# A hybrid RG-LRU and sparse-attention layer in fp32 on one core: the prologue rearranged (loads, modulation sums, turning and rounding of x, a third pair of weight buffers)

## The chip, the cores and the metric

The kernel runs on one NeuronCore of a Trainium2 chip. The metric is the device time of one execution in microseconds, and lower is better. Three runs of the kernel before were timed: 1127.08, 1128.11 and 1128.51 us, median 1128.11.

## The reference

One layer (DEPTH is 1) over a prompt of 1024 positions and a sample of 64 positions, D_MODEL 1024, all in float32:

```python
mod = silu(c) @ w_mod + b_mod                      # c: one vector for the prompt, one for the sample
shift, scale, gate = split(mod, 3)
h = rms_norm(x, g_norm) * (1 + scale) + shift
u = h @ w_in                                       # 1024 x 5192
xa, za, q, k, v, zb, iq, ik, iw = split(u, ...)
ya = rms_norm(rg_lru(causal_conv(xa))) * silu(za)
yb = rms_norm(top_k_attention(q, k, v, scores from iq, ik, iw)) * silu(zb)
y  = rms_norm(x + gate * (concat(ya, yb) @ w_out), g_final)
```

The change touches only what comes before and at the very start of `h @ w_in`: the norm of x, the modulation, h, and the first five blocks of output columns (`ik` with `iw`, and the four blocks of `iq`).

## The kernel before

All products with weights are done in a split form: a weight tile w is rounded to fp32r (`w_hi`, by ScalarE) and the rest of it is kept (`w_lo = w - w_hi`, by GpSimd); h is split likewise into `h_hi` and `h_lo`. `split3` (L564 to L568) issues three matmuls per 128 rows of the contraction: w_hi with h_hi, w_hi with h_lo, w_lo with h_hi. Columns of h are positions: 1028 for the prompt (with four of padding) and 64 for the sample, 1092 in all, cut in three chunks of 364 (`all_cols`) for PSUM.

The order of the work is written out by hand, engine by engine, with semaphores; the parts run on every engine in the order in which they stand.

**Loads (SyncE, L588 to L622).** The two vectors c, then w_mod for shift and scale in eight blocks of 256 columns (`load_mod`, 1 MB each): blocks 0 and 1, eleven loads of small vectors into `vrows`, x in tiles 0 to 3 (128 positions each, 512 KB), w_mod block 2, x tiles 4 to 8, w_mod blocks 3 to 7, then w_in for `ik` (72 columns) and for the first block of `iq`. `load_w` has two slots in `w_raw`; a load from the third on waits until GpSimd has split the block that lay in its slot.

**Modulation.** TensorE does six of the eight blocks (`mod_part`, L1428: silu(c) is the stationary side with two columns, 256 columns of w_mod move, eight matmuls, each of which the trace shows as two). VectorE copies each result, two rows of 256, to `mod_rows` (`read_mod`, L1822) and TensorE turns it into columns (L1479). VectorE does blocks 3 and 4 together (L1866 to L1876): w_mod times silu(c) as a per-partition scalar, added up over the eight k in `mod_acc`, 512 columns wide, for each of the two c; TensorE then adds up over the partitions with a column of ones (L1474). VectorE adds the bias and forms `shiftscale` (L1881, L1884).

**x.** ScalarE squares each tile as it lands and sums (`square_x`, L1035). VectorE makes 1/rms with a root from ScalarE between (`inv_rms`, L1804), once for tiles 0 to 3 and once for tiles 4 to 8, and writes for each tile a diagonal matrix with it (`diag_x`, L1828). TensorE turns and scales the tile in one by multiplying with that matrix (`turn_x`, L1440, eight matmuls per tile, two entries each in the trace), and ScalarE copies the result from PSUM to `x_t` (`read_turned`, L1048). A turn takes two of six PSUM banks, so that of tile i waits until tile i - 3 is read.

**TensorE's order:** block 0, the vectors turned (L1457, VectorE copies them to `vec` first of all its work, L1801), block 1, tiles 0 to 3, block 2, tiles 4 to 8, blocks 5, 6, 7, the sums of VectorE's blocks, the turns of the six others, then the projections.

**h.** For each of the eight k (128 channels) VectorE writes h over `x_t` (L1897, two instructions, since prompt and sample have other scalars), ScalarE rounds it to `h_hi` (L1085), and the rest `h_lo` is made by VectorE (L1893), for k = 2 and 5 by GpSimd (`POOL_LOW`, L895).

**First projections (L1499 to L1513).** k is outside: as soon as a k of h is split, its products for `ik` (j = 0, 72 columns wide) and the first block of `iq` (j = 1) are done, in six PSUM banks. Between the two VectorE has computed the decay constants (`soft`, L1843 to L1864) ahead of its modulation sums. Then TensorE turns the cached and the new index keys (L1518, L1527, with a copy by ScalarE between), and does blocks j = 2, 3, 4 of `iq` (`project`, L1482). Block 2 uses the slots of block 0, so it can be split (ScalarE L1104, GpSimd L888) only when the last product of j = 0 is done. VectorE meanwhile makes the operands of the index scores (L1910 to L1932). The index scores, the selection, the recurrence, the attention and the output follow; nothing in them is changed.

Memory matters at one point: `x_in`, where x lands, is free once x is turned, and `h_hi` and `h_lo` lie over `w_mod_raw`.

## Time and profile before

| | |
|---|---|
| Median of three runs | 1128.11 us |
| The profiled execution | 1130.15 us |
| Its span in the profile | 1128.3 us |
| TensorE busy | 1039.0 us, 92% of the span |
| VectorE busy | 864.4 us, 77% |
| ScalarE, GpSimd busy | 494.7 us, 392.2 us |
| Mean granted TensorE clock | 0.973 of full speed |

The profile is one execution with every instruction's start and end. The profiled execution lies 2.04 us above the median of the runs, and 1.85 us of its time lies outside the span. A matmul's end is modelled, and matmuls overlap, so the time one costs in a stream is the distance between starts, not the mean duration; VectorE's and ScalarE's instructions overlap too, by about 0.08 us. The granted clock is the share of full speed that TensorE had in a stretch. The chain is the sequence of work, each piece released by the one before it, that ends last.

### The profile page before, as it was taken

How to read it: one execution, taken by the hardware profiler on the slowest of the kernel's cores; microseconds unless marked ns; L12 is line 12 of the kernel's file. 1: busy time of each engine (PE TensorE's matmuls, PEld its weight loads, DVE VectorE, ACT ScalarE, POOL GpSimd, SP SyncE). 2: the span in 40 equal slices, each digit the busy share in tenths (PEclk: the TensorE clock that was granted, in tenths of full speed). 3: DMA queues.
4: the chain of work that ended last, by engine and by line, in shares of the span. 5: the costliest groups of instructions: out<-in, count | busy, mean ns of one | idle time of the engine just before them, and what ended most of it. 6: DMA issues, size and time to landing. Idle time of an engine off the chain costs nothing.

```text
span 1128.3 us, 16568 instructions
## 1 busy us (share of the span) xinstructions
PE 1039.0 (92%) x5914; PEld 931.5 (83%) x5914; DVE 864.4 (77%) x1643; ACT 494.7 (44%) x827; POOL 392.2 (35%) x247
## 2 busy tenths in 40 slices
PE   5989888999989998989899996899999999999996
PEld 3679666999989998989899995778878878888873
DVE  1578899999998899999999996677667656444344
ACT  4442565211223676765556324556555534111111
POOL 0223665221112444554545571233331332212120
PEclk9989999999999998989999998999999999999998
DMA  9613010232341022222113632243322336132221
GB/s 298 191 43 80 6 40 1 77 115 77 97 135 47 19 80 80 80 80 74 48 39 97 212 105 71 72 108 94 95 57 66 94 94 232 55 114 94 84 66 56
DMA packets 128281, 100.78 MB, mean 89 GB/s; under 512 B 12177, under 2 KB 119201, under 8 KB 128225
## 3 DMA queue, kind: packets, MB, share of 16 engines
...
q8 instruction: 34, 0.56, 0.2%
q14 instruction: 23, 0.18, 0.0%
...
## 4 chain that ended last, share of the span: by engine, by line
PE 55%; DVE 25%; issue 14%; ACT 4%; DMA 1%; SPq 1%; POOL 1%; DVEq 0%; ACTq 0%
PE ps L566 15%; PE ps L568 15%; PE ps L567 15%; DVE scores L1994 6%; PE ps L1715 5%; DVE best L1990 4%; DVE y_a L2043 3%; DVE hidden L2038 2%; DVE conv L2016 2%; DVE scores L1954 2%; PE ps L1450 2%; PE ps L1435 1%; DVE mult L2033 1%; DVE mult L2024 1%; DMA x_in<-in_x_prompt 1%
## 5 line engine op out<-in xcount | busy, mean ns | idle before, releaser
L566 PE MATMUL ps<-h_hi,w_hi 128*128 128x364 f32 (+3 forms) x984 | 323.8, 329 | 5.1 <-DVE h_lo L1893 4.1
L567 PE MATMUL ps<-h_lo,w_hi 128*128 128x364 f32 (+3 forms) x984 | 322.8, 328 | 0.0
L568 PE MATMUL ps<-h_hi,w_lo 128*128 128x364 f32 (+3 forms) x984 | 322.5, 328 | 0.0
L888 POOL TENSOR_TENSOR w_lo<-w_raw,w_hi 128x1024 fp32r<-128x1024 f32 (+1 forms) x41 | 107.1, 2613 | 316.9 <-ACT w_hi L1079 316.9
L566 PEld LDWEIGHTS ps<-h_hi,w_hi 128*128 128x128 f32 (+1 forms) x984 | 186.4, 189 | 6.8 <-issue 4.2
L567 PEld LDWEIGHTS ps<-h_lo,w_hi 128*128 128x128 f32 (+1 forms) x984 | 186.5, 190 | 1.2
L568 PEld LDWEIGHTS ps<-h_hi,w_lo 128*128 128x128 f32 (+1 forms) x984 | 186.4, 189 | 0.7
L1994 DVE MATCH_REPLACE8 scores<-best,scores 128x512 f32<-128x512 f32 (+6 forms) x204 | 172.3, 858 | 0.0
L1990 DVE MAX8 best<-scores 128x8 f32<-128x512 f32 (+6 forms) x204 | 162.8, 860 | 1.8
L998 POOL TENSOR_TENSOR y_lo<-y_raw,y_hi 128x1024 fp32r<-128x1024 f32 (+1 forms) x18 | 41.3, 2295 | 142.2 <-ACT y_hi L1352 142.2
L2169 DVE TENSOR_TENSOR pt_lo<-ps,pt_hi 128x512 fp32r<-128x512 f32 (+2 forms) x82 | 53.6, 656 | 45.1 <-ACT pt_hi L1370 44.6
L1095 ACT ACTIVATE stage<-ps 128x364 f32<-128x364 f32 (+3 forms) x66 | 28.7, 461 | 130.7 <-PE ps L568 121.9
L1370 ACT ACTIVATE pt_hi<-ps 128x512 fp32r<-128x512 f32 (+2 forms) x82 | 46.4, 568 | 54.6 <-PE ps L1715 54.5
L970 POOL TENSOR_TENSOR q_lo<-q_raw,q_hi 128x512 fp32r<-128x512 f32 (+1 forms) x18 | 21.9, 1218 | 131.9 <-ACT q_hi L1280 131.9
L2216 DVE SCALAR_TENSOR_TENSOR acc<-ps,rstd,acc 128x1024 f32<-128x1024 f32 (+1 forms) x9 | 11.5, 1283 | 70.8 <-PE ps L568 70.8
L1079 ACT ACTIVATE w_hi<-w_raw 128x1024 fp32r<-128x1024 f32 (+1 forms) x41 | 43.1, 1052 | 49.4 <-PE ps L568 36.7
L1954 DVE SCALAR_TENSOR_TENSOR scores<-relu,iw,scores 128x384 f32<-128x384 f32 (+3 forms) x63 | 58.2, 968 | 3.7 <-ACT relu L1134 3.2
L566 PE MATMUL ps<-woa_hi,y_hi 128*128 128x512 f32 (+1 forms) x144 | 56.5, 392 | 1.6 <-DVE acc L2132 1.6
L566 PE MATMUL ps<-wob_hi,y_hi 128*128 128x512 f32 (+1 forms) x144 | 57.0, 396 | 0.0
L568 PE MATMUL ps<-wob_hi,y_lo 128*128 128x512 f32 (+1 forms) x144 | 56.9, 395 | 0.0
L567 PE MATMUL ps<-wob_lo,y_hi 128*128 128x512 f32 (+1 forms) x144 | 56.8, 395 | 0.0
L567 PE MATMUL ps<-woa_lo,y_hi 128*128 128x512 f32 (+1 forms) x144 | 56.1, 390 | 0.0
...
## 6 DMA issues: line engine op xcount, KB each, us to landing
...
```

What stands on the lines that cost most here:

```text
L566: nc.tensor.matmul(out, w_part_hi, x_hi, start=first, stop=False)
L567: nc.tensor.matmul(out, w_part_hi, x_lo, start=False, stop=False)
L568: return nc.tensor.matmul(out, w_part_lo, x_hi, start=False, stop=last)
L888: pool.tensor_tensor(w_lo[:, slot, :, 0:width], w_raw[:, slot, :, 0:width], f32(w_hi[:, slot, :, 0:width]), ALU.subtract).then_inc(w_lo_do ...
L998: pool.tensor_tensor(y_lo[:, e % 2, :, 0:rows_], y_raw[:, e % 2, :, 0:rows_], f32(y_hi[:, e % 2, :, 0:rows_]), ALU.subtract).then_inc(y_lo ...
L1079: nc.scalar.activation(w_hi[:, slot, :, 0:width], w_raw[:, slot, :, 0:width], ACT.Copy).then_inc(w_hi_done, 1)
L1370: nc.scalar.activation(pt_hi[0:kr, n % 2, 0:GROUP * rows_], ps[0:kr, 4 + n % 2, 0:GROUP * rows_], ACT.Copy).then_inc(pt_hi_done, 1)
L1715: x = nc.tensor.matmul(ps[0:kr, 4 + n % 2, rows_ * h:rows_ * (h + 1)], probs_of(u)[0:rows_, P * t:P * t + kr], diag_of(u)[0:rows_, 0:rows_ ...
L1954: x = V.scalar_tensor_tensor(out, relu[0:rows_, v % 3, 0:n], iw[0:rows_, i, h:h + 1], out, ALU.mult, ALU.add)
L1990: V.max(w[i][1], w[i][0]).then_inc(select, 1)
L1994: V.match_replace(w[i][0], w[i][1], w[i][0], TAKEN).then_inc(select, 1)
L2169: V.tensor_tensor(pt_lo[0:kr, n % 2, 0:GROUP * rows_], ps[0:kr, 4 + n % 2, 0:GROUP * rows_], f32(pt_hi[0:kr, n % 2, 0:GROUP * rows_]), ALU ...
```

## The change

The loads come in another order: w_mod block 2 goes ahead of the small vectors, and blocks 3 and 4 stand between x tiles 3 and 4. VectorE sums four blocks (0, 2, 4, 5), each by itself and 256 columns wide, spread between its other work; TensorE does blocks 1, 3, 6, 7, in the order block 1, vectors, tiles 0 to 3, block 3, tiles 4 to 8, sums of blocks 0, 2, 4, turns of 1 and 3, blocks 6 and 7, sum of 5, turns of 6 and 7. VectorE scales x in place (`scale_x`, 128 x 1024 per tile), and the turn becomes a plain transpose against the identity. ScalarE forms and rounds h in one instruction from `x_t` (Identity with a scale and a bias per partition), while VectorE writes the unrounded h to `h_raw`, which lies where `h_lo` does. The first k is cut in chunks, and TensorE may start with the first. The block j = 2 gets buffers of its own (`w_third_hi`, `w_third_lo`, in the freed `x_in`), is rounded by ScalarE after k = 4 and its rest made by GpSimd after the rest of h for k = 5; its load no longer stands behind the wait for all of h on SyncE. The decay constants move behind h on VectorE.

```diff
--- before.py
+++ after.py
 MOD_CHUNKS = 8
 MOD_CH = 2 * D // MOD_CHUNKS
-DVE_CHUNKS = (3, 4)
-PE_CHUNKS = tuple(m for m in range(MOD_CHUNKS) if m not in DVE_CHUNKS)
-DVE_COLS = slice(MOD_CH * DVE_CHUNKS[0], MOD_CH * (DVE_CHUNKS[-1] + 1))
+DVE_CHUNKS = (0, 2, 4, 5)
+PE_CHUNKS = (1, 3, 6, 7)
+def mod_bank(n):
+    return 3 if n == len(PE_CHUNKS) - 1 else 6
...
     zh = Zone(zone_h)
     h_hi = zh.take("h_hi", [P, KT, TP], F32R)
+    h_raw = at("h_raw", [P, KT, TP], F32, zh.end)
     h_lo = zh.take("h_lo", [P, KT, TP], F32R)
     z = Zone(zone_scores)
-    x_diags = z.take("x_diags", [P, NT, P], F32)
     mod_rows = z.take("mod_rows", [P, 2 * D], F32)
-    mod_acc = z.take("mod_acc", [P, 2, MOD_CH * len(DVE_CHUNKS)], F32)
+    mod_acc = z.take("mod_acc", [P, len(DVE_CHUNKS), 2, MOD_CH], F32)
...
+    w_third_hi = at("w_third_hi", [P, KT, P], F32R, zone_x + 6 * nbytes([P, TP], F32))
+    w_third_lo = at("w_third_lo", [P, KT, P], F32R, zone_x + 7 * nbytes([P, TP], F32))
...
             load_mod(0)
             load_mod(1)
+            load_mod(2)
...
                 if i == 3:
-                    load_mod(2)
-            for m in range(3, MOD_CHUNKS):
+                    load_mod(3)
+                    load_mod(4)
+            for m in range(5, MOD_CHUNKS):
                 load_mod(m)
             load_w(0, IK, 72)
             for m in range(4):
                 load_w(J_IQ + m, IQ + P * m)
-                if m == 0:
+                if m == 1:
...
             for k in POOL_LOW:
+                pool.wait_ge(h_full, k + 1)
                 pool.wait_ge(h_hi_done, k + 1)
-                pool.tensor_tensor(h_lo[:, k, :], x_t[:, k, :], f32(h_hi[:, k, :]), ALU.subtract).then_inc(h_lo_pool, 1)
-            for j in range(2, J_Q + 2):
+                pool.tensor_tensor(h_lo[:, k, :], h_raw[:, k, :], f32(h_hi[:, k, :]), ALU.subtract).then_inc(h_lo_pool, 1)
+            pool.wait_ge(w_hi_done, J_IQ + 2)
+            pool.tensor_tensor(w_third_lo[:, :, :], w_raw[:, 0, :, :], f32(w_third_hi[:, :, :]),
+                               ALU.subtract).then_inc(w_lo_done, 1)
+            for j in range(3, J_Q + 2):
                 split_w(j, j % 2)
...
             split_w(0, 1, None, 72)
             split_w(1, 1)
+            def round_h(k, b, cols):
+                return nc.scalar.activation(h_hi[:, k, cols], x_t[:, k, cols], ACT.Identity,
+                                            bias=mod[:, k, b:b + 1], scale=shiftscale[:, k, b:b + 1])
+            act.wait_ge(mod_step, 2)
+            act.wait_ge(xt_read, NT)
+            round_h(0, 0, all_cols(0)).then_inc(h_first_hi, 1)
+            round_h(0, 0, all_cols(1)).then_inc(h_first_hi, 1)
             for k in range(KT):
-                act.wait_ge(h_full, 2 * k + 2)
-                nc.scalar.activation(h_hi[:, k, :], x_t[:, k, :], ACT.Copy).then_inc(h_hi_done, 1)
+                round_h(k, 0, slice(0 if k else 2 * CH, S0))
+                round_h(k, 1, slice(S0, TP)).then_inc(h_hi_done, 1)
+                if k == 4:
+                    act.wait_ge(w_landed[0], 2 * 16)
+                    nc.scalar.activation(w_third_hi[:, :, :], w_raw[:, 0, :, :], ACT.Copy).then_inc(w_hi_done, 1)
...
             read_set(0, stage[:, 0, :], ACT.Copy, 72)
-            split_w(0, 2, 3)
...
                 pe.wait_ge(wmod_in[m], 16)
                 n = PE_CHUNKS.index(m)
-                if n >= 2:
-                    pe.wait_ge(mod_rows_done, n - 1)
+                if n == len(PE_CHUNKS) - 1:
+                    pe.wait_ge(xt_read, NT - 1)
+                elif n >= 1:
+                    pe.wait_ge(mod_rows_done, n)
                 for k in range(KT):
-                    x = nc.tensor.matmul(ps[0:2, 6 + n % 2, 0:MOD_CH], silc[:, k, :],
+                    x = nc.tensor.matmul(ps[0:2, mod_bank(n), 0:MOD_CH], silc[:, k, :],
                                          w_mod_raw[:, k, MOD_CH * m:MOD_CH * (m + 1)],
                                          start=(k == 0), stop=(k == KT - 1))
                 x.then_inc(mod_chunk, 1)
             def turn_x(i):
                 n = tile_at(i)[1]
-                pe.wait_ge(x_diag, i + 1)
+                pe.wait_ge(x_scaled, i + 1)
...
                 for k in range(KT):
                     b = 2 * (i % 3) + k // 4
-                    x = nc.tensor.matmul(ps[:, b, P * (k % 4):P * (k % 4) + n], x_in[0:n, i, P * k:P * (k + 1)],
-                                         x_diags[0:n, i, 0:n], start=True, stop=True)
+                    x = nc.tensor.transpose(ps[:, b, P * (k % 4):P * (k % 4) + n], x_in[0:n, i, P * k:P * (k + 1)],
+                                            ident[0:n, 0:n])
                 x.then_inc(xt_ready, 1)
-            mod_part(0)
+            def sum_chunk(m):
+                n = DVE_CHUNKS.index(m)
+                pe.wait_ge(mod_acc_step, 2 * KT * (n + 1))
+                for q in range(MOD_CH // P):
+                    for b in range(2):
+                        c = 448 + 2 * (MOD_CH // P * m + q) + b
+                        x = nc.tensor.matmul(ps[:, 7, c:c + 1], mod_acc[:, n, b, P * q:P * (q + 1)], ones[:, 0:1],
+                                             start=True, stop=True)
+                return x
+            def turn_chunk(m):
+                pe.wait_ge(mod_rows_done, PE_CHUNKS.index(m) + 1)
+                for q in range(MOD_CH // P * m, MOD_CH // P * (m + 1)):
+                    x = nc.tensor.transpose(ps[:, 7, 448 + 2 * q:450 + 2 * q], mod_rows[0:2, P * q:P * (q + 1)],
+                                            ident[0:2, 0:2])
+                return x
+            mod_part(PE_CHUNKS[0])
             pe.wait_ge(const_done, 3)
...
-            mod_part(1)
             for i in EARLY_TILES:
                 turn_x(i)
-            mod_part(2)
+            mod_part(PE_CHUNKS[1])
             for i in LATE_TILES:
                 turn_x(i)
-            for m in PE_CHUNKS[3:]:
-                mod_part(m)
-            pe.wait_ge(xt_read, NT)
-            pe.wait_ge(mod_acc_step, 2 * KT)
-            dve_blocks = range(DVE_COLS.start // P, DVE_COLS.stop // P)
-            for m in dve_blocks:
-                for b in range(2):
-                    cols = slice(P * m - DVE_COLS.start, P * (m + 1) - DVE_COLS.start)
-                    nc.tensor.matmul(ps[:, 0, 2 * m + b:2 * m + b + 1], mod_acc[:, b, cols], ones[:, 0:1],
-                                     start=True, stop=True)
-            pe.wait_ge(mod_rows_done, len(PE_CHUNKS))
-            for m in (m for m in range(16) if m not in dve_blocks):
-                x = nc.tensor.transpose(ps[:, 0, 2 * m:2 * m + 2], mod_rows[0:2, P * m:P * (m + 1)], ident[0:2, 0:2])
-            x.then_inc(mod_ready, 1)
-            def project(j, s, slot, width=P, first=False, chunk=all_cols):
+            for m in DVE_CHUNKS[:3]:
+                sum_chunk(m)
+            for m in PE_CHUNKS[:2]:
+                turn_chunk(m)
+            mod_part(PE_CHUNKS[2])
+            mod_part(PE_CHUNKS[3])
+            sum_chunk(DVE_CHUNKS[3])
+            turn_chunk(PE_CHUNKS[2])
+            turn_chunk(PE_CHUNKS[3]).then_inc(mod_ready, 1)
+            def project(j, s, slot, width=P, first=False, chunk=all_cols, third=False):
                 pe.wait_ge(w_lo_done, j + 1)
+                hi, lo = (w_third_hi, w_third_lo) if third else (w_hi[:, slot, :, 0:width], w_lo[:, slot, :, 0:width])
                 for c in range(NCH):
                     if not first:
                     cols = chunk(c)
                     out = ps[0:width, 3 * project.parity + c, 0:cols.stop - cols.start]
                     for k in range(KT):
-                        x = split3(k, w_hi[:, slot, k, 0:width], w_lo[:, slot, k, 0:width],
+                        x = split3(k, hi[:, k, :], lo[:, k, :],
                                    h_hi[:, k, cols], h_lo[:, k, cols], out, k == 0, k == KT - 1)
                     x.then_inc(set_ready, 1)
                 project.parity = 1 - project.parity
...
             for k in range(KT):
                 if k in POOL_LOW:
                     pe.wait_ge(h_lo_pool, POOL_LOW.index(k) + 1)
-                else:
+                elif k:
                     pe.wait_ge(h_lo_done, k + 1 - sum(q < k for q in POOL_LOW))
                 for j in range(2):
                     width = (72, P)[j]
                     for c in range(NCH):
+                        if k == 0 and j == 0:
+                            pe.wait_ge(h_first_lo if c < NCH - 1 else h_lo_done, c + 1 if c < NCH - 1 else 1)
                         cols = (all_cols, index_cols)[j](c)
                         x = split3(k, w_hi[:, j, k, 0:width], w_lo[:, j, k, 0:width], h_hi[:, k, cols], h_lo[:, k, cols],
                                    ps[0:width, 3 * j + c, 0:cols.stop - cols.start], k == 0, k == KT - 1)
...
-                project(j, j, j % 2, chunk=index_cols)
+                project(j, j, j % 2, chunk=index_cols, third=m == 1)
...
             def read_mod(m):
                 n = PE_CHUNKS.index(m)
                 dve.wait_ge(mod_chunk, n + 1)
-                V.tensor_copy(mod_rows[0:2, MOD_CH * m:MOD_CH * (m + 1)], ps[0:2, 6 + n % 2, 0:MOD_CH]).then_inc(mod_rows_done, 1)
-            def diag_x(i):
-                V.tensor_scalar(x_diags[:, i, :], ident[:, :], rstd[:, 0, i:i + 1], None, ALU.mult).then_inc(x_diag, 1)
+                V.tensor_copy(mod_rows[0:2, MOD_CH * m:MOD_CH * (m + 1)], ps[0:2, mod_bank(n), 0:MOD_CH]).then_inc(mod_rows_done, 1)
+            def scale_x(i):
+                x = x_in[0:tile_at(i)[1], i, :]
+                V.tensor_scalar(x, x, rstd[0:tile_at(i)[1], 0, i:i + 1], None, ALU.mult).then_inc(x_scaled, 1)
+            def sum_mod(m):
+                n = DVE_CHUNKS.index(m)
+                dve.wait_ge(wmod_in[m], 16)
+                for k in range(KT):
+                    src = w_mod_raw[:, k, MOD_CH * m:MOD_CH * (m + 1)]
+                    for b in range(2):
+                        out = mod_acc[:, n, b, :]
+                        if k == 0:
+                            x = V.tensor_scalar(out, src, silc[:, k, b:b + 1], None, ALU.mult)
+                        else:
+                            dve.wait_ge(mod_acc_step, 2 * KT * n + 2 * k + b - 1)
+                            x = V.scalar_tensor_tensor(out, src, silc[:, k, b:b + 1], out, ALU.mult, ALU.add)
+                        x.then_inc(mod_acc_step, 1)
             dve.wait_ge(const_done, 3)
-            read_mod(0)
-            read_mod(1)
+            dve.wait_ge(silc_done, 1)
+            sum_mod(DVE_CHUNKS[0])
+            read_mod(PE_CHUNKS[0])
+            sum_mod(DVE_CHUNKS[1])
             dve.wait_ge(sq_done, len(EARLY_TILES))
             inv_rms(0, ssq[:, 0, :], rstd[:, 0, :], P, slice(0, len(EARLY_TILES)))
             for i in EARLY_TILES:
-                diag_x(i)
+                scale_x(i)
+            sum_mod(DVE_CHUNKS[2])
             dve.wait_ge(sq_done, NT)
             inv_rms(1, ssq[:, 0, :], rstd[:, 0, :], P, slice(len(EARLY_TILES), NT))
             for i in LATE_TILES:
-                diag_x(i)
-            read_mod(2)
+                scale_x(i)
+            read_mod(PE_CHUNKS[1])
+            sum_mod(DVE_CHUNKS[3])
+            read_mod(PE_CHUNKS[2])
+            read_mod(PE_CHUNKS[3])
+            dve.wait_ge(mod_ready, 1)
+            V.tensor_tensor(mod[:, :, :], ps[:, 7, 448:480].rearrange("p (m b) -> p m b", b=2),
+                            vec[:, 0:16].unsqueeze(2).broadcast_to([P, 16, 2]), ALU.add).then_inc(mod_step, 1)
+            dve.wait_ge(mod_step, 1)
...
+            dve.wait_ge(mod_step, 2)
+            dve.wait_ge(xt_read, NT)
+            dve.wait_ge(const_done, 3)
+            def full_h(k, b, cols):
+                return V.tensor_scalar(h_raw[:, k, cols], x_t[:, k, cols], shiftscale[:, k, b:b + 1],
+                                       mod[:, k, b:b + 1], ALU.mult, ALU.add)
+            def h_low(k, cols=slice(0, TP)):
+                return V.tensor_tensor(h_lo[:, k, cols], h_raw[:, k, cols], f32(h_hi[:, k, cols]), ALU.subtract)
+            full_h(0, 0, all_cols(0)).then_inc(h_first_full, 1)
+            full_h(0, 0, all_cols(1)).then_inc(h_first_full, 1)
+            full_h(0, 0, slice(2 * CH, S0))
+            full_h(0, 1, slice(S0, TP)).then_inc(h_full, 1)
+            for c in range(NCH - 1):
+                dve.wait_ge(h_first_full, c + 1)
+                dve.wait_ge(h_first_hi, c + 1)
+                h_low(0, all_cols(c)).then_inc(h_first_lo, 1)
+            dve.wait_ge(h_full, 1)
+            dve.wait_ge(h_hi_done, 1)
+            h_low(0, all_cols(NCH - 1)).then_inc(h_lo_done, 1)
+            for k in range(1, KT):
+                full_h(k, 0, slice(0, S0))
+                full_h(k, 1, slice(S0, TP)).then_inc(h_full, 1)
+                if k not in POOL_LOW:
+                    dve.wait_ge(h_full, k + 1)
+                    dve.wait_ge(h_hi_done, k + 1)
+                    h_low(k).then_inc(h_lo_done, 1)
...
```

## Rows read from the trace of the kernel before

**Rows 1.** The page, busy time: us, share of the span, instructions.
```profile
PE 1039.0 (92%) x5914; PEld 931.5 (83%) x5914; DVE 864.4 (77%) x1643; ACT 494.7 (44%) x827; POOL 392.2 (35%) x247
```

**Rows 2.** The chain that ended last, 0 to 160 us: start, us, what.
```profile
9.27 7.87 DMA x_in<-in_x_prompt
...
21.21 9.04 PE ps L1450 x64
...
33.79 9.27 PE ps L1450 x80
43.06 10.45 PE ps L1435 x48
53.51 1.88 PE ps L1474 x16
55.39 0.84 PE ps L1479 x12
```

**Rows 3.** Timeline, 0 to 62 us: start, us, engine, line, form, count, idle before.
```profile
7.38 5.80 PE L1435 MATMUL ps<-w_mod_raw,silc 128*2 128x256 f32 x16 [7.38 <-DMA w_mod_raw<-in_w_mod]
...
13.64 0.31 DVE L1801 COPY vec<-ps 128x144 f32<-128x144 f32 x1 [12.74 <-PE ps L1458]
...
19.86 0.18 DVE L1810 RECIPROCAL rstd<-norm_q 128x4 f32<-128x4 f32 x1 [1.35 <-ACT norm_q L1046]
...
20.87 0.88 DVE L1828 TENSOR_SCALAR x_diags<-ident,rstd 128x128 f32<-128x128 f32 x4
...
38.23 9.36 DVE L1874 SCALAR_TENSOR_TENSOR mod_acc<-w_mod_raw,silc,mod_acc 128x512 f32<-128x512 f32 x14
...
44.18 0.68 ACT L1079 ACTIVATE w_hi<-w_raw 128x576 fp32r<-128x576 f32 x1 [0.48 <-DMA w_raw<-in_w_in]
...
56.69 1.99 DVE L1897 TENSOR_SCALAR x_t<-x_t,shiftscale,mod 128x1028 f32<-128x1028 f32 x4
...
60.35 0.55 PE L566 MATMUL ps<-h_hi,w_hi 128*72 128x364 f32 x1 [4.13 <-DVE h_lo L1893]
```

**Rows 4.** The tile mod_acc: count, duration ns min/median/max, first and last start.
```profile
L1874 DVE SCALAR_TENSOR_TENSOR mod_acc<-w_mod_raw,silc,mod_acc x14: 743/744/745, 38.2 to 46.8; 128x512 f32<-128x512 f32 x14
```

**Rows 5.** Timeline of TensorE, the turned cache of k (a stream of transposes).
```profile
659.63 1.04 PE L1640 MATMUL ps<-ident,cache_k_rows 128*128 128x128 f32 x8
```

**Rows 6.** Groups by form, ScalarE whole kernel, VectorE 0 to 125 us: busy us, mean ns.
```profile
L1217 ACT ACTIVATE conv<-padded,conv_cols 128x1092 f32<-128x1092 f32 x8 | 10.4, 1304 | 0.3
...
L1893 DVE TENSOR_TENSOR h_lo<-x_t,h_hi 128x1092 fp32r<-128x1092 f32 x6 | 7.7, 1292 | 0.7 <-ACT h_hi L1085 0.7
```

**Rows 7.** Timeline, 60 to 66 us, VectorE and GpSimd.
```profile
62.27 4.21 DVE L1897 TENSOR_SCALAR x_t<-x_t,shiftscale,mod 128x1028 f32<-128x1028 f32 x4
62.38 3.10 POOL L895 TENSOR_TENSOR h_lo<-x_t,h_hi 128x1092 fp32r<-128x1092 f32 x1 [11.24 <-ACT h_hi L1085]
```

**Rows 8.** Timeline, 82 to 86 us, TensorE, GpSimd and VectorE.
```profile
82.83 0.60 PE L1518 MATMUL ps<-ident,cache_ik 128*64 128x128 f32 x4
...
83.37 2.34 POOL L888 TENSOR_TENSOR w_lo<-w_raw,w_hi 128x1024 fp32r<-128x1024 f32 x1 [10.07 <-ACT w_hi L1079]
...
83.47 2.79 DVE L1910 CAST ik_hi<-stage 64x1024 fp32r<-64x1024 f32 x1 [6.43 <-PE ps L1518]
...
84.31 0.47 PE L1527 MATMUL ps<-ident,stage 72*128 72x72 f32 x4 [0.56 <-ACT ikw_rows L1107]
...
85.77 0.40 PE L566 MATMUL ps<-h_hi,w_hi 128*128 128x280 f32 x1 [0.99 <-POOL w_lo L888]
```

**Rows 9.** Windows: us, busy PE PEld DVE ACT POOL, clock, DMA; last row PE alone.
```profile
54.00:60.40 6.40, 2.27 (x26) 2.20 (x26) 3.84 (x8) 2.12 (x2) 0.00 (x0) 0.67 0.00 0
60.40:70.00 9.60, 9.60 (x57) 8.67 (x58) 9.36 (x11) 4.24 (x4) 3.10 (x1) 0.86 0.00 0
...
86.00:100.00 14.00, 14.00 (x98) 14.00 (x98) 13.50 (x19) 3.13 (x6) 4.98 (x2) 0.88 0.39 96
...
297.00:298.00 1.00, 0.18 (x2) 1.00 0.33 135
```

41 lines of the change are left out of this document (7 added, 34 removed).

## The prediction

> **What bounds the kernel now.** I read the page first: TensorE is busy for 92% of the span [rows 1], so time is won only where it stands idle, runs at the low clock, or does what can be left out. Then the chain of the first 160 us [rows 2]. The reader should see that the prologue is TensorE's from 21.2 us on without a break: tiles 0 to 3 turned, block 2, tiles 4 to 8 (9.27 us for 80 matmuls), blocks 5 to 7 (10.45, so 3.48 a block), sums, turns. Ahead of that stands x tile 3, landing at 17.14. The timeline [rows 3] gives the marks: VectorE has the modulation complete at 56.69 (mark M) and TensorE's first product starts 3.66 us later, at 60.35. Its first eight steps end at 82.83 [rows 8]: 22.5 us, of which about 2.7 at the start are at half clock, 1.2 of 2.4 GHz (0.86 granted over 9.6 us, twice the missing 0.14 [rows 9]), so 2.65 a step and 3.9 for the first. Then come small turns, and at 85.77 block j = 2, after 0.99 us of waiting for GpSimd's w_lo [rows 8]. From there to 115 us TensorE does not wait, and what follows starts when its products are done, so I let a shift of 85.77 pass to the end one for one.
>
> A difference of 0.2% is 2.26 us, about what a measurement of this kernel can tell from no change.
>
> **Loads.** From 17.14 [rows 2] to 44.18 [rows 3] the six last w_mod blocks, five x tiles and 288 KB of w_in land, 8.95 MB in 27.0 us: 331 GB/s, or 3.2 us a block. Block 0 lands at 7.38 as before, block 1 at about 10.5, the vectors 3.2 us later than before, x tile 3 at 20.3. The last blocks end where they did, near 43.5.
>
> **VectorE's chain becomes the bound.** Its first work is the copy of the vectors, behind TensorE's transposes, behind block 1 at the low clock: 10.5 + 5.8 for the block [rows 3] + 0.5 = 16.8, so it is free at 17.2 where it was at 13.95.
> - One block's sum: 14 multiply-adds of 256 columns and two cheap products. At 512 columns they start 0.663 us apart ((9.36 - 0.74)/13) [rows 3, 4]. Pure scaling gives 0.33; the slope from 1292 ns at 1092 columns [rows 6] to 744 at 512 gives 0.95 ns a column, so 0.42. I take 0.40, near the slope, since a fixed part is plain in both: 14 x 0.40, plus 0.27 each for two single-source products (0.20 apart at 128 columns [rows 3]), 6.1 us. Bounds 5.1 and 6.4.
> - A tile scaled in place: 1024 columns; the pairs of 1028 and 64 take 1.0 (from 56.69) [rows 3], so 0.67.
> - 1/rms: 1.0 us after the root (19.86 to 20.87) [rows 3], 0.5 before.
>
> Added up: 17.2, block 0 to 23.3, a copy 0.3, block 2 to 29.7, 1/rms to 31.2, four tiles to 33.9, block 4 to 40.0. The second root stands on ScalarE behind five squares and four copies of turned tiles, 1.0 to 1.2 each by their width beside [rows 6], which began when the first root was through at 30, so it comes at 41.3; 1/rms is done at 42.5 and tile 4 scaled at 43.3. Before, the turning of tile 4 began at 33.8 [rows 2]. That is the cost of the change: 9.5 us later at this point. Neither x (tile 8 lands near 34) nor the DMA limits it.
>
> **TensorE from tile 4.** A transpose costs 0.11 ((1.04 - 0.27)/7) [rows 5] where two passes cost 0.23 [rows 2]: 0.9 a tile, five tiles to 47.8. Sums of three blocks: 16 passes took 1.88 [rows 2], here 24, 2.8, to 50.6. Four turns of rows, 0.3 (12 in 0.84 [rows 2]). Blocks 6 and 7, 7.0, to 57.9. Last sum and turns 1.2, to 59.1; then the two small VectorE instructions, 0.46 as before, M at 59.6. From tile 4 on TensorE needs 15.8 us where it needed 22.4, but it starts 9.5 later: **M is 2.9 us later**. With the bounds of the multiply-add (three blocks are on this path) between nothing and 3.8 later; the early blocks and tiles are covered, since TensorE waits from 17 to 32.
>
> **From M to the first product.** VectorE writes four pieces of h (364, 364, 300, 64): 1.3 us by the pair of 1.0 and two more fixed parts; ScalarE's first piece runs beside it. The row of the same form, Identity with two operands per partition, costs 1304 ns for 1092 [rows 6]; with a third of the columns about 0.7. Then a third of the subtraction of 1.29 [rows 6], 0.5. The first product starts 1.95 after M instead of 3.66: 1.7 won.
>
> **But GpSimd takes it back.** A rest of h on GpSimd takes 3.10, and VectorE's instructions beside it stand (four took 4.21 where four take 1.99) [rows 7, 3]. The order on VectorE: k = 0 done at M + 2.8, k = 1 at 5.1, h of k = 2 at 6.05, GpSimd's rest at 9.2. TensorE wants k = 2 at 1.95 + 3.9 + 2.65 = 8.5: 0.7 to 0.8 lost. VectorE goes on with k = 3 and 4, k = 5 is GpSimd's until 17.2, just in time. Then GpSimd makes the rest of the third weights, 2.34 alone [rows 8], and in [rows 8] the VectorE instruction beside it ran 2.79. Here it is the rest for k = 6 that stands: ready at 21.05 where TensorE wants it at 19.95, 1.1 lost. (Were VectorE first each time, GpSimd would take its turn before k = 7, with about the same loss, unless it came last of all: none.) Eight steps end at M + 26.4; before it was 26.14. **0.3 lost**, bounds 1.7 won and 1.0 lost. A clock that is high at the start wins nothing here, k = 2 being bound by GpSimd. ScalarE needs 1.5 per k and is ahead. The moved decay constants, 16 tiny instructions at the 0.2 of the five steps of 1/rms [rows 3], take 3.3 us behind the last rest and end beside TensorE's last step, so they cost nothing; if that cover is gone the keys start up to 1 us later, beside block j = 2. SyncE loads the third block before the wait for h, so it has landed; the cached index keys are still behind that wait and land (2.3 us) just before they are used.
>
> **After the eight steps.** The third pair takes away the wait of 0.99 (the turns end at 84.78, block j = 2 starts at 85.77) [rows 8]: **1.0 won**. Behind it the clock was low: 0.88 granted over 14 us [rows 9], so about 3.4 us at half speed and 1.6 lost. At 297 us the clock held over a gap of 1.12 us with transposes ahead of it [rows 9]. The gap here shrinks to about 0.6, so I take it that it holds: **1.6 won**, bound nothing.
>
> **Sum.** 2.9 + 0.3 - 1.0 - 1.6 = +0.6 us on the profiled execution's 1130.15. That execution lies 2.0 above the median of the runs; on the median it gives 1128.7.
>
> **The rivals.**
> - *Faster: the multiply-adds are cheap and the rests don't collide.* By pure scaling M is about level; with no GpSimd losses the eight steps win 1.7, and 2.6 are won after them: down to -4, with half of each -3, so 1125. For it: only 9.5 us of delay at tile 4 stand against 6.6 saved behind it, and three separate gains follow. Against: the fixed part of an instruction [rows 4, 6]. Chance 0.27.
> - *Slower: the clock falls while tiles 4 to 8 are turned.* From 43 to 51 us TensorE would do transposes and one-column sums only; before, after 2.8 us of such sums and turns, the clock fell (0.67 granted from 54 to 60.4, so low from about 56.2 [rows 9]). If it falls near tile 6, some 20 transposes cost twice 0.11 and block 6 costs 5.8 instead of 3.48 [rows 3]: with the sums slower too, +5 to +6 us, 1134. It decides if the clock is not full when block 6 starts. Against: before, it held through the sums themselves. Chance 0.13. The Trainium skill, TensorE: Matmul & The Clock Gate, Part 4 on the transpose mode, says that transposes do not count as activity for the clock; by that rule this rival would be the result. The full clock at 297 us after 0.9 us of transposes speaks mildly against it, and no row shows a longer stretch.
> - *Slower by the forecast's own chain*, with the dearer ends (0.42 a multiply-add, or a second collision, or a clock that falls at the gap all the same): +2.5 to +3.5, 1131. Chance 0.18.
>
> The forecast itself, within 0.2%: 0.42. The range takes in the faster rival's full price and most of the slow clock's: 1124.5 to 1134. The likeliest case's own range is 1126 to 1130.3. Faster by over 0.2%: 0.27; slower by over 0.2%: 0.31.
>
> **What would show it.** In the changed kernel's timeline: the multiply-adds 0.40 apart; VectorE without idle time from 17 to 40 us; TensorE idle for some 15 us until 32; tile 4 turned from 43 on; M at 59.6; the first product 1.95 later; a wait for GpSimd at k = 2 and for VectorE at k = 6; no wait at j = 2 and a full clock behind it. A start of block j = 2 near 88 (M + 28.4) confirms the sum; it was 85.77, and what the clock gives back comes after it. An M before 58 or a low clock at block 6 would show it wrong.

## The result, and the profile after

The changed kernel takes 1134.58 us, median of four runs (1130.57 to 1135.24), against 1128.31 for the kernel before beside it: ratio 1.004, 95% interval 1.0024 to 1.0057. Twelve more runs of it in the experiments gave 1133.69 (1132.08 to 1137.10), ratio 1.0042 (1.0024 to 1.006). It is slower by 0.4%, which is more than the 0.2% of no change. The median of the first four lies 0.58 us above the range of the forecast; its ratio on the 1128.11 us that the forecast started from gives 1132.6, inside the range.

The profiled execution was the fastest of the four: 1130.57 us, span 1128.8. Against [rows 1], TensorE is busy for 14.5 us less and VectorE for 16.2 us more:

```profile
PE 1024.5 (91%) x5822; PEld 917.8 (81%) x5822; DVE 880.6 (78%) x1693; ACT 497.1 (44%) x837; POOL 391.3 (35%) x247
```

VectorE's timeline of the prologue (start, us busy, engine, line, form, count, idle time before; the small steps of 1/rms left out), which answers to [rows 3]:

```profile
16.66 0.31 DVE L1846 COPY vec<-ps 128x144 f32<-128x144 f32 x1 [15.75 <-PE ps L1508]
17.00 0.62 DVE L1884 TENSOR_SCALAR mod_acc<-w_mod_raw,silc 128x256 f32<-128x256 f32 x2
17.53 5.63 DVE L1887 SCALAR_TENSOR_TENSOR mod_acc<-w_mod_raw,silc,mod_acc 128x256 f32<-128x256 f32 x14
...
39.70 0.17 DVE L1853 TENSOR_SCALAR norm_v<-ssq 128x5 f32<-128x5 f32 x1
...
41.74 3.40 DVE L1874 TENSOR_SCALAR x_in<-x_in,rstd 128x1024 f32<-128x1024 f32 x5
...
61.58 0.19 DVE L1910 TENSOR_TENSOR mod<-ps,vec 128x32 f32<-128x32 f32 x1 [0.91 <-PE ps L1500]
61.81 0.17 DVE L1913 SCALAR_TENSOR_TENSOR shiftscale<-mod,vec 128x16 f32<-128x16 f32 x1
62.02 1.42 DVE L1922 TENSOR_SCALAR h_raw<-x_t,shiftscale,mod 128x364 f32<-128x364 f32 x4
```

Block 0 takes from 17.00 to 23.07. VectorE then stands idle only for 0.27 and 0.83 us, each time for ScalarE's root, until tile 4 is scaled at 42.5; it never waits for a load. TensorE's timeline of the same execution, which answers to [rows 2, 3]:

```profile
31.71 5.35 PE L1481 MATMUL ps<-ident,x_in 128*128 128x128 f32 x32 [15.09 <-DVE x_in L1874]
36.98 3.62 PE L1466 MATMUL ps<-w_mod_raw,silc 128*2 128x256 f32 x16
42.55 4.35 PE L1481 MATMUL ps<-ident,x_in 128*128 128x128 f32 x40 [1.95 <-DVE x_in L1874]
46.83 3.56 PE L1492 MATMUL ps<-ones,mod_acc 128*128 128x1 f32 x24
50.31 0.58 PE L1500 MATMUL ps<-ident,mod_rows 2*128 2x2 f32 x4
50.83 9.40 PE L1466 MATMUL ps<-w_mod_raw,silc 128*2 128x256 f32 x32
60.16 1.05 PE L1492 MATMUL ps<-ones,mod_acc 128*128 128x1 f32 x8
61.14 0.41 PE L1500 MATMUL ps<-ident,mod_rows 2*128 2x2 f32 x4
64.03 0.55 PE L577 MATMUL ps<-h_hi,w_hi 128*72 128x364 f32 x1 [2.48 <-DVE h_lo L1927]
```

Here the reader should see blocks 6 and 7 at 50.83: 9.40 us for what the forecast had at 7.0. The modulation is complete (M) at 62.02, 5.3 after the 56.69 of before, and the first product starts at M + 2.01. Block j = 2 starts at 89.59, where before had 85.77 [rows 8]. The windows (us, then busy PE, PEld, DVE, ACT, POOL, the granted clock, the DMA share, GB/s) show why, and answer to [rows 9]:

```profile
17.00:32.00 15.00, 0.29 (x2) 0.29 (x3) 14.55 (x41) 7.23 (x14) 0.00 (x0) 0.65 1.06 344
46.00:48.00 2.00, 2.00 (x22) 1.77 (x20) 2.00 (x6) 2.00 (x4) 0.00 (x0) 1.00 0.03 8
48.00:50.00 2.00, 2.00 (x14) 2.00 (x15) 2.00 (x6) 1.44 (x2) 1.42 (x1) 0.69 0.01 4
50.00:54.00 4.00, 4.00 (x14) 1.77 (x15) 1.52 (x4) 0.00 (x0) 4.00 (x2) 0.50 0.02 4
86.00:100.00 14.00, 13.44 (x109) 13.19 (x107) 12.51 (x29) 5.62 (x14) 2.52 (x1) 1.00 0.56 140
700.00:750.00 50.00, 45.41 (x279) 35.96 (x280) 33.14 (x114) 27.08 (x64) 13.27 (x19) 0.97 0.39 106
```

The clock fell at about 49, during the one-column sums, and block 6 ran at 1.2 GHz. Behind block j = 2 it was full, where before had 0.88 [rows 9]. So the start loses 3.8 us and gets 1.6 back at once, in this profile.

In the eight steps GpSimd's rests do stretch VectorE as forecast:

```profile
66.99 4.22 DVE L1922 TENSOR_SCALAR h_raw<-x_t,shiftscale,mod 128x1028 f32<-128x1028 f32 x4
68.10 3.06 POOL L909 TENSOR_TENSOR h_lo<-h_raw,h_hi 128x1092 fp32r<-128x1092 f32 x1 [13.02 <-DVE h_raw L1922]
...
78.86 2.40 POOL L911 TENSOR_TENSOR w_third_lo<-w_raw,w_third_hi 128x1024 fp32r<-128x1024 f32 x1
78.98 3.43 DVE L1927 TENSOR_TENSOR h_lo<-h_raw,h_hi 128x1092 fp32r<-128x1092 f32 x1
```

### The profile page after: what moved, and what is told of

It reads as the page before. It is cut to its first block, busy times and chain, and to the rows that moved or that the text cites. A ratio compares the mean times of both kernels' runs of the same rounds, so it can differ in the third digit from the quotient of the medians.

```text
span 1128.8 us, 16452 instructions
## 1 busy us (share of the span) xinstructions
PE 1024.5 (91%) x5822; PEld 917.8 (81%) x5822; DVE 880.6 (78%) x1693; ACT 497.1 (44%) x837; POOL 391.3 (35%) x247
## 4 chain that ended last, share of the span: by engine, by line
PE 54%; DVE 26%; issue 13%; ACT 4%; DMA 1%; DVEq 0%; SPq 0%; POOL 0%; ACTq 0%
PE ps L577 15%; PE ps L578 15%; PE ps L579 15%; DVE scores L2062 6%; PE ps L1760 5%; DVE best L2058 4%; DVE y_a L2111 3%; DVE hidden L2106 2%; DVE conv L2084 2%; DVE scores L2022 2%; PE ps L1466 1%; DVE mod_acc L1887 1%; DVE mult L2101 1%; DVE mult L2092 1%; DMA w_mod_raw<-in_w_mod 1%
## 5 line engine op out<-in xcount | busy, mean ns | idle before, releaser
L577 PE MATMUL ps<-h_hi,w_hi 128*128 128x364 f32 (+3 forms) x960 | 315.7, 329 | 2.5 <-DVE h_lo L1927 2.5
L578 PE MATMUL ps<-h_lo,w_hi 128*128 128x364 f32 (+3 forms) x960 | 314.5, 328 | 0.0
L579 PE MATMUL ps<-h_hi,w_lo 128*128 128x364 f32 (+3 forms) x960 | 314.1, 327 | 0.0
L901 POOL TENSOR_TENSOR w_lo<-w_raw,w_hi 128x1024 fp32r<-128x1024 f32 (+1 forms) x40 | 104.2, 2605 | 318.0 <-ACT w_hi L1096 318.0
L577 PEld LDWEIGHTS ps<-h_hi,w_hi 128*128 128x128 f32 (+1 forms) x960 | 180.8, 188 | 4.2 <-issue 2.5
L578 PEld LDWEIGHTS ps<-h_lo,w_hi 128*128 128x128 f32 (+1 forms) x960 | 181.0, 189 | 1.2
L579 PEld LDWEIGHTS ps<-h_hi,w_lo 128*128 128x128 f32 (+1 forms) x960 | 180.7, 188 | 0.8
L578 PE MATMUL ps<-woa_lo,y_hi 128*128 128x512 f32 (+1 forms) x144 | 56.2, 390 | 0.0
```

The source lines that it names most:

```text
L577: nc.tensor.matmul(out, w_part_hi, x_hi, start=first, stop=False)
L578: nc.tensor.matmul(out, w_part_hi, x_lo, start=False, stop=False)
L579: return nc.tensor.matmul(out, w_part_lo, x_hi, start=False, stop=last)
L901: pool.tensor_tensor(w_lo[:, slot, :, 0:width], w_raw[:, slot, :, 0:width], f32(w_hi[:, slot, :, 0:width]), ALU.subtract).then_inc(w_lo_do ...
```

## The experiments

Twelve runs were made beside the first; two of them, of the changed kernel and of the kernel before, have no edit. The table has them all. "Missing" is the mean over the runs of span x (1 - granted clock): the microseconds of full clock not granted, in work and in waiting together. The profiles show 1.00 ahead of 17 us, also while the first block of the modulation takes 5.56 us against 3.62 later, so what is missing there is not in it. The ratio comes from all runs beside each other and lies nearer to that of the mean spans than to that of the medians (t: 0.9984, the medians give 0.9973). The kernel before is given for each of the three sets that ran on one chip each.

| kernel | us, median (runs) | ratio to before, interval | mean span | missing |
|---|---|---|---|---|
| before, set 1 / 2 / 3 | 1128.69 (35) / 1128.73 (33) / 1129.46 (25) | 1 | 1127.3 / 1127.2 / 1127.7 | 26.9 / 26.9 / 27.4 |
| changed (first four and set 1) | 1134.58 (4), 1133.69 (12) | 1.0042 (1.0024 to 1.006) | 1132.1 | 35.0 |
| m: modulation, x and loads alone (1) | 1136.91 (10) | 1.0074 (1.0054 to 1.0094) | 1135.6 | 37.8 |
| ht: h part and third pair alone (1) | 1126.34 (10) | 0.9982 (0.996 to 1.0004) | 1125.3 | 25.2 |
| t: third pair alone (3) | 1126.37 (10) | 0.9984 (0.9963 to 1.0004) | 1125.7 | 24.9 |
| xht: changed, two blocks on VectorE (1) | 1126.19 (10) | 0.9976 (0.9954 to 0.9997) | 1124.5 | 29.4 |
| sums_last (2) | 1133.48 (10) | 1.004 (1.0021 to 1.0059) | 1131.4 | 36.8 |
| six_early (2) | 1129.86 (10) | 1.0012 (0.9994 to 1.0031) | 1128.2 | 33.5 |
| xht_warm, 20 products (2) | 1123.14 (10) | 0.9944 (0.9926 to 0.9961) | 1121.2 | 25.3 |
| xht_late, 48 products (2) | 1129.62 (12) | 1.0007 (0.999 to 1.0023) | 1128.1 | 24.9 |
| xht_warm10, 10 products (3) | 1126.24 (8) | 0.997 (0.9955 to 0.9985) | 1124.5 | 28.0 |
| before_warm (3) | 1132.02 (10) | 1.0021 (1.0006 to 1.0036) | 1130.2 | 27.0 |
| before_2 (3) | 1132.39 (1) | | 1130.6 | 32.8 |

**The changed kernel again** (no edit).

> The changed kernel once more, for the spread of its time and a second profile. Theory A (the start: VectorE's chain of sums hands tile 4 over 9 us later, block 6 runs at half clock, M comes at 62.0; +5.3 at M, 2.25 left behind block j = 2): the start of this profile repeats within 0.2 us (M 62.0, block j = 2 at 89.9, TensorE low from 49 to 55), and what its time lies above 1130.6 arises behind 200 us, where spells of low clock fall in one execution and not in the other. Rival B (the start itself differs between executions, as block 6 at full clock would make it): M moves by 2 us or more between this profile and the first, and the end moves with it. Time 1133 to 1135 by A.

Measured: 1133.69, with a profile of 1132.64 us. Its start is another one, on TensorE:

```profile
42.40 4.35 PE L1481 MATMUL ps<-ident,x_in 128*128 128x128 f32 x40 [0.61 <-DVE x_in L1874]
46.68 2.84 PE L1492 MATMUL ps<-ones,mod_acc 128*128 128x1 f32 x24
49.45 0.41 PE L1500 MATMUL ps<-ident,mod_rows 2*128 2x2 f32 x4
49.78 7.07 PE L1466 MATMUL ps<-w_mod_raw,silc 128*2 128x256 f32 x32
60.65 0.36 PE L577 MATMUL ps<-h_hi,w_hi 128*72 128x364 f32 x1 [2.48 <-DVE h_lo L1927]
```

and its windows:

```profile
48.00:50.00 2.00, 2.00 (x20) 1.84 (x19) 2.00 (x6) 1.30 (x2) 1.57 (x1) 1.00 0.01 4
50.00:54.00 4.00, 4.00 (x20) 1.61 (x19) 1.78 (x5) 0.00 (x0) 4.00 (x2) 1.00 0.05 9
700.00:750.00 50.00, 45.56 (x264) 36.40 (x265) 30.46 (x107) 24.77 (x61) 12.16 (x18) 0.90 0.33 85
```

The same instructions, but block 6 at full clock: M at 58.6 and block j = 2 at 86.20, 3.4 us earlier than in the first profile. Rival B was right about the start, but not that the end moves with it. The execution ended 2.1 us later, so 5.5 us were lost behind block j = 2. The last row shows 3.5 of them: between 700 and 750 us, far from any change, 10% of the clock is missing instead of 3%. The rest fell earlier, in spells that the first profile lacks (granted 0.98 against 0.99 from 100 to 297 us, 0.97 against 0.98 from 297 to 600). One profile of each kernel cannot settle a difference of 0.4%; from here on the medians and the missing clock of all runs count, and profiles show the mechanism.

**The parts.** m is the kernel before with

```diff
-DVE_CHUNKS = (3, 4)
+DVE_CHUNKS = (0, 2, 4, 5)
...
-            mod_part(0)
+            mod_part(PE_CHUNKS[0])
...
-                    x = nc.tensor.matmul(ps[:, b, P * (k % 4):P * (k % 4) + n], x_in[0:n, i, P * k:P * (k + 1)],
-                                         x_diags[0:n, i, 0:n], start=True, stop=True)
+                    x = nc.tensor.transpose(ps[:, b, P * (k % 4):P * (k % 4) + n], x_in[0:n, i, P * k:P * (k + 1)],
+                                            ident[0:n, 0:n])
```

and the loads in the new order; ht is the rest of the change alone (VectorE and ScalarE's h, and `w_third_hi`, `w_third_lo`).

> The kernel before with the new order of loads, VectorE's four sums of 256 columns and x scaled in place alone; h in one piece and two pairs of weights. Theory A: M at 62.0 with block 6 at half clock, block j = 2 near 85.8 + 5.3 = 91.1; slower by 4 to 6 us, 1132.5 to 1134.5. Rival B (the prologue's part is level, the loss comes later): within 1 us of before.

> The kernel before with the h part and the third pair alone; modulation, x and the order of loads as before, so the modulation is complete (M) near 56.7. Theory A (the prologue's order is the whole loss): block j = 2 starts near M + 27.9 = 84.6 and finds a full clock; 1.0 to 2.8 us faster than before, 1125.5 to 1127.3. Rival B (the loss lies in the eight steps and behind them, by GpSimd's rests beside VectorE or the spells of low clock that they bring): no faster than before, 1128 to 1132.

Measured: m +0.74%, some 8 us, the upper end exceeded; ht -0.18%, some 2 us, within its range. Together they make 6 us, and the whole change 4.7: within the intervals they add up. Theory A stands on both sides: **the prologue's order is the loss.** That the rest is a gain is likely, but not clear of the noise (0.996 to 1.0004). In m's profile the modulation is complete at 61.4 and block j = 2 starts at 91.96, 6.2 us after that of before, so 2 of the 8 us come behind it. TensorE's waits in m, 40 to 100 us (engine, line, releaser: us in total, times, longest), are the two old ones, for h and for w_lo, and a new one for the scaled tile 4:

```profile
PE ps L571 <- DVE h_lo L1897: 4.1, 1, 4.1
PE ps L1459 <- DVE x_in L1849: 1.5, 1, 1.5
PE ps L571 <- POOL w_lo L895: 1.0, 1, 1.0
```

**Which half of the prologue's order.** xht is the changed kernel with the modulation's old split: `DVE_CHUNKS = (3, 4)` summed 512 wide, six blocks on TensorE, and with it before's order of the loads and of TensorE's blocks; x scaled in place, h and the third pair stay.

> The changed kernel, but VectorE keeps the two blocks that it had (9.4 us at 512 columns) and TensorE does the other six; x scaled in place, the h part and the third pair stay. Theory A (four sums on VectorE are what holds tile 4 back; scaling in place saves TensorE 4.5 us): tiles are turned as soon as they are scaled, the clock is warm from block 2 on, M falls to 50 to 52, and the time is 6 to 9 us under before, 1119.5 to 1122.5. Rival B (the order of loads bounds M, the last blocks landing at 43 to 44 and two more passes behind): M at 54 to 55, 3 to 5 us under before. Rival C (scaling in place with its turns is what costs): M at 57 or later, no faster than before.

Measured: 1126.19, 0.24% under before and some 7 us under the changed kernel. In its profile M is at 53.0, between A's and B's, and block j = 2 at 80.62, 5.2 us ahead of before; but the end wins only 2 to 3 us, less than B's 3 to 5. M is later than A had it because TensorE stands 2.1 us ahead of its last block until VectorE, busy with its sums, has copied an earlier one; B's landing of the last block (44 us) is not what it waits for. C falls. So the two more blocks on VectorE, with the orders of loads and of TensorE's blocks that go with them, are what costs; nothing else differs between the two kernels, and the split and the orders were not tried apart. What the profile shows of the orders is that block 1, now TensorE's first, lands later (10.64 against 7.38), so that VectorE starts its own work 3.0 us later (16.66 against 13.64) of the 8.8 us by which tile 4 is late. That the start's gain did not reach the end is the second finding, below.

**What stands between tile 4 and M.**

```diff
             for i in LATE_TILES:
                 turn_x(i)
+            mod_part(PE_CHUNKS[2])
+            mod_part(PE_CHUNKS[3])
             for m in DVE_CHUNKS[:3]:
                 sum_chunk(m)
             for m in PE_CHUNKS[:2]:
                 turn_chunk(m)
-            mod_part(PE_CHUNKS[2])
-            mod_part(PE_CHUNKS[3])
```

> The changed kernel, but the one-column sums of blocks 0, 2 and 4 and the turns of blocks 1 and 3 come behind blocks 6 and 7 instead of ahead of them. Theory A (the turns of the tiles and the one-column sums ahead of block 6 let the clock fall; in one of two profiles of the changed kernel block 6 ran at half clock, in the other at full): blocks 6 and 7 start near 47 and run at full clock in every profile (7.1 us for the two), M at 58.5 to 59.5; 1 to 2 us faster than the changed kernel in the median, 1131.5 to 1132.5. Rival B (it is the turning of the tiles alone, or the phase of the chip's clock at that moment): block 6 at half clock here as well in some executions, no difference in the median, 1133.5.

Measured: 1133.48, no difference. Blocks 6 and 7 ran at full clock (first row), and then the clock fell in the sums behind them (second row):

```profile
48.00:55.00 7.00, 7.00 (x34) 2.64 (x32) 5.05 (x13) 2.64 (x4) 5.22 (x2) 1.00 0.01 4
55.00:60.00 5.00, 5.00 (x37) 4.95 (x36) 0.41 (x1) 0.00 (x0) 1.28 (x1) 0.76 0.38 105
```

So in this one profile A was right about block 6, and wrong about M (61.3, where it had 58.5 to 59.5; tile 4 started 1.2 us later than in the changed kernel) and about the time, which is B's: here the sums and the first products of the eight steps paid in place of block 6 (the clock was not full again before 67 us).

```diff
             mod_part(PE_CHUNKS[1])
+            mod_part(PE_CHUNKS[2])
             for i in LATE_TILES:
                 turn_x(i)
+            pe.wait_ge(mod_rows_done, 3)
...
-            mod_part(PE_CHUNKS[2])
             mod_part(PE_CHUNKS[3])
```

(six_early, with block 6 in bank 7 and read by VectorE ahead of its sum of block 5.)

> The changed kernel, but TensorE does block 6 directly behind block 3, ahead of tiles 4 to 8, in another bank. Theory A (TensorE behind tile 4 is the path to M, 15.8 us of work with block 6 in it): M is 3.5 us earlier than with block 6 behind the tiles, 55.0 to 58.5; about 3.5 us faster than the changed kernel, 1129.5 to 1130.5, level with before. Rival B (VectorE's sum of block 5, ready at 51.5, or the last block's landing at 43.5 bounds M): M at 56 to 57, 2 us faster, 1131.5. Rival C (what a kernel wins at M is not passed on, because low-clock spells behind 100 us take it back): under 1 us faster.

Measured: 1129.86, 3.5 to 4 us under the changed kernel: A's time. Its M is at 59.4, past A's 58.5, since tile 4 now starts at 44.89 and block 7 ran cold (5.30 us). C falls by its time. B's 1131.5 is within the interval, but TensorE waits neither for VectorE's sum nor for a load ahead of M in this profile. TensorE stands idle for VectorE ahead of tile 4 (1.95 and 0.61 us in the two profiles of the changed kernel), so that much of block 6 is free there, where all of it was path behind. That is less than the 3.5 us of A; the rest of the gain is not explained by it, and 1.5 us less of the clock is missing than in the changed kernel (33.5 against 35.0).

**Work in the gap, and a shift.** Behind the last turn of the modulation, small products without use (they change no result):

```diff
             x.then_inc(mod_ready, 1)
+            for k in range(20):
+                nc.tensor.matmul(ps[0:2, 6, 0:P], silc[:, k % KT, :], ident[:, :], start=True, stop=True)
```

> The variant with two blocks on VectorE, and on TensorE 20 small matrix products without use behind the last turn of the modulation, in the 2.5 us in which it waits for h (they change no result). Theory A (the half clock of the first products comes from the small turns and the gap ahead of them): the first products run at full clock, block j = 2 starts 1.5 to 2.5 us earlier than 80.6, and the median falls by as much, to 1124 to 1124.8. Rival B (the clock falls all the same, from what was done before): the start of block j = 2 and the median are unchanged, 1126.2. Rival C (the products delay the first one): 0 to 0.5 us slower.

> The same with 48 of those products instead of 20, so that the first product starts about 3 us later than with 20, in the same state of the clock, and everything behind it is only shifted. Theory A (a shift of the first product passes to the end one for one, on the average over executions): 2.8 to 3.2 us slower than with 20. Rival B (where the spells of low clock behind 600 us fall hangs on the time since the start, so that a shift is taken back or doubled by one or two spells of 1.7 us each): a difference under 1.5 us or over 4.5 us.

> The variant with two blocks on VectorE and 10 products without use instead of 20; with 20 they ran from 52.5 to 58.6 and kept the first product back from 55.1 to 58.6, and the median still fell by 3 us. Theory A (it is the work in the gap that holds or restores the clock, 10 products of 0.11 to 0.21 us each pass end near 55.5, and no delay is paid): first product at 55 to 56, the median 1 to 3 us under that with 20, 1120 to 1122. Rival B (with 20 the gain came of the shift of what follows against the spells of low clock, not of the work in the gap): the median returns towards 1126.

> The kernel before with 20 such products in the 4.1 us between the last turn of the modulation (56.2) and the first product (60.35), nothing else. Theory A (work in the gap spares the half clock at the start of the eight steps, in which before spent 2.7 us): the products end at 60.5 at full clock or 62.5 with some at half, the eight steps start warm and end 0 to 1.3 us earlier; 0 to 1.5 us faster, 1127 to 1128.5. Rival B (the order of before's later spells shifts in its favour as it did with two blocks and x scaled): 3 us or more faster. Rival C (the delay of the first product counts in full): 1 to 2 us slower.

In the profiles of xht_warm and xht_late the 20 and 48 products (each shown as two) and the first product stand so, one line pair each:

```profile
52.46 6.20 PE L1503 MATMUL ps<-ident,silc 128*2 128x128 f32 x40
58.58 0.39 PE L571 MATMUL ps<-h_hi,w_hi 128*72 128x364 f32 x1
```

```profile
52.52 10.64 PE L1503 MATMUL ps<-ident,silc 128*2 128x128 f32 x96
63.09 0.39 PE L571 MATMUL ps<-h_hi,w_hi 128*72 128x364 f32 x1
```

With 20, the first product came 3.5 us later than in xht and the median fell by 3 us, to **1123.14, the best of all, 0.56% under before**. With 10, the first product came at 55.78, block j = 2 at 80.19, the earliest of all, and the median went back to 1126.24. With 48 the first product came 4.5 us after that with 20, at full clock from end to end, and the median rose by 6.5.

None of the three expectations for 20 products holds: the first products did run at full clock, as A had it, but block j = 2 started at 81.62, 1.0 us later than in xht, and the median fell below A's range. What fell with it is the missing clock, 25.3 us against 29.4. For 10 products rival B holds (they ran in another set, so the ratios are to be compared: 0.9944 with 20, 0.997 with 10). For 48 the shift turned out as 4.5 us, also at block j = 2 (86.13), not the 3 that both theories were written for. The median rose by 2 us more than the shift, so one for one does not hold exactly; but as much of the clock is missing as with 20 (24.9 and 25.3), so B's reason, more spells, is not shown either.

In before_warm the clock was full through the whole gap and the eight steps,

```profile
56.00:66.00 10.00, 10.00 (x79) 8.46 (x78) 9.70 (x14) 3.95 (x4) 3.12 (x1) 1.00 0.01 2
```

and half of the gain went at once: TensorE then waited 1.64 us instead of 0.99 for GpSimd's w_lo, so that block j = 2 started at 85.17, 0.6 us earlier. Its median is 0.2% worse, some 2.4 us: a little past C's time, and not its mechanism, since the first product was not kept back (60.29). The cold clock of the eight steps had covered a part of the wait for w_lo, and in this profile the rest was lost behind 300 us.

**The third pair alone, and before once more.** t has `w_third_hi`, `w_third_lo` of the diff and nothing else; before_2 has no edit.

> The kernel before with the third pair of weight buffers alone. Theory A (the prediction's two terms: no wait of 0.99 us ahead of block j = 2, and the clock holds over the shorter gap): block j = 2 at 85.1 with the clock full behind it, 1.0 to 2.6 us faster, 1126 to 1127.7. Rival B (the wait goes but GpSimd makes the third weights beside VectorE and holds up h in the eight steps): a wait for h_lo of 0.3 to 1 us appears in the eight steps, no gain, 1128.3 to 1129.

> The kernel before once more, for a second profile of it. Theory A (the start of before hardly changes between executions, so the 1.5 us between the starts of the two profiles of the changed kernel and before is no measure of it, but its typical end is 1 to 2 us earlier than in the first profile, with fewer spells of low clock): modulation complete at 56.7, block j = 2 at 85.8 within 0.3 us, span 1126 to 1127. Rival B (the start of before moves too, by a spell more or less): block j = 2 at 83.5 to 84.5 with TensorE at full clock for the first products, span 1124 to 1126.

t: 1126.37, 0.16% under before, theory A. Its row and window at block j = 2, no wait and a full clock:

```profile
85.20 0.37 PE L568 MATMUL ps<-h_hi,w_third_hi 128*128 128x280 f32 x1
...
86.00:100.00 14.00, 14.00 (x111) 14.00 (x110) 13.46 (x20) 4.16 (x9) 5.13 (x2) 1.00 0.23 59
```

The h part on top of it (ht) gives nothing at the end that the runs can tell, though its block j = 2 starts 1.4 us earlier in the profiles (83.76 against 85.20). before_2: block j = 2 at 86.70 and a span of 1130.6; both expectations missed. Its clock behind j = 2 was 0.88 again, as in the first profile.

## Why the prediction came out as it did

It forecast 1128.7 with "no change" likeliest (0.42) and gave 0.31 to slower; slower it is, by 4.7 us. That the time still falls near the upper end of the stated range is owed to the width of the range, which takes in most of the slow clock's price, and not to the sum. Step by step:

- **VectorE's chain: right.** Free at 17.0 (forecast 17.2); a block's sum 6.1 us, as forecast; tiles scaled at 0.68 each (0.67); second 1/rms done by 41.7 (42.5); tile 4 turned at 42.4 to 42.55 (43.3). TensorE idle 15.1 us ahead of 31.7 (forecast: some 15 until 32).
- **TensorE from tile 4: right at full clock.** 58.6 - 42.4 = 16.2 us in the second profile (15.8). M at 58.6 against 59.6. In the first profile the rival "slower: the clock falls while tiles 4 to 8 are turned" happened in part: the tiles themselves kept the full clock (4.35 for 40, 0.11 each), the sums behind them did not. The Trainium skill, TensorE: Matmul & The Clock Gate, Part 4, says that transposes do not count as activity. The trace disagrees for the float32 transposes of this kernel: from 31.7 to 37.0, after 15 us of idle time, TensorE did nothing but transposes, and the clock rose from half to full within them (in the second profile near 37.7, in transposes that ran from 31.56 to 38.2):

```profile
32.00:34.00 2.00, 2.00 (x11) 2.00 (x10) 2.00 (x5) 0.28 (x1) 0.00 (x0) 0.50 1.09 232
34.00:36.00 2.00, 2.00 (x15) 2.00 (x14) 2.00 (x6) 2.00 (x4) 0.00 (x0) 0.73 1.09 348
36.00:37.00 1.00, 1.00 (x11) 0.83 (x10) 1.00 (x4) 1.00 (x2) 0.00 (x0) 1.00 1.09 345
```

- **First product at M + 1.95: right** (2.01). **GpSimd takes it back: the mechanism right, its size too large.** The collisions are there (4.22 and 3.43 us above), but TensorE waited only 0.4 for VectorE and 0.2 for GpSimd in the second profile, and not at all in the first, whose steps began cold. Block j = 2 came at M + 27.6 in both (forecast M + 28.4). That the part wins nothing is so at the end (ht and t end alike), not at block j = 2, where ht is 1.4 us ahead of t.
- **After the eight steps: right in place.** No wait ahead of j = 2, and the clock full behind it, in every profile with the third pair. That the shorter gap is the reason is not shown: m, which keeps the wait (1.0), had the full clock behind block j = 2 too. t alone is worth 0.16%, about 2 us; forecast 2.6.
- **The step that failed** is the sum itself, where it let the clock enter as one term of -1.6 us at one gap and passed a shift "to the end one for one". By the table the changed kernel misses 35.0 - 27.0 = 8.0 us more of the full clock than before. Not all of it costs time. In the changed kernel what is missing ahead of tile 4 is covered, since tile 4 is not there yet: the windows from 17 us to the end of the first 32 transposes have 0.66 (17 to 36.98) and 0.60 (17 to 38.17), and the wait for the first product adds 0.8 in one of them, 7.6 and 8.5 us together. Before, TensorE works without a break from 21.2 us on, and what is covered lies mainly in the wait between the last turn and the first product: 0.50 from 56.2 to 60.4, and as much in before_2, with 0.8 more ahead of 21.2: 2.1 and 2.8 us. So 5.6 of the 8.0 are covered, and 2.4 fall in work. Of the 4.7 us of loss, 2.3 is then left for the schedule, where the forecast had 2.9 + 0.3 - 1.0 = 2.2. The schedule was right to a microsecond; the clock, taken as 1.6 won, was 2.4 lost. For m the same working gives 10.9 more missing, 6.5 of them covered, 4.4 in work, and 8.3 - 4.4 = 3.9 for the schedule, where the forecast of M was 2.9. This split takes what is covered from two profiles of each kernel (one of m) and the rest from all runs, and is an estimate; the runs show the sum of both. The windows that give the covered clock, the changed kernel's two and before's:

```profile
17.00:36.98 19.98, 5.27 (x32) 5.11 (x32) 19.54 (x53) 10.50 (x19) 0.00 (x0) 0.66 1.07 333
17.00:38.17 21.17, 6.61 (x33) 6.45 (x34) 20.73 (x56) 11.86 (x21) 0.00 (x0) 0.60 1.07 334
56.20:60.40 4.20, 0.07 (x2) 0.08 (x2) 3.84 (x8) 2.12 (x2) 0.00 (x0) 0.50 0.00 0
```

- **Faster by cheap multiply-adds: fell.** They start 0.40 apart, as taken.

**Open:** why a later or a more broken start brings more low clock far behind. In the 14 profiles the stretch from 700 to 750 us has either 0.97 or 0.90 of the clock, with the same instructions; the changed kernel showed both. The Trainium skill, the same page, Part 1, says that the watch on TensorE's activity runs free of the program; by that rule the same program meets it at another moment in each execution, and the two profiles of the changed kernel agree (half clock from about 49 us in one, from about 62 in the other). It does not explain why the medians of xht, xht_warm and xht_warm10 differ by 3 us with starts within 1.4. Their missing clock goes the same way (29.4, 25.3, 28.0), but why it does is not shown. A delay in fine steps would tell; it was not tried.
